# A two-block transformer step on one core: its opening in four strips of the feature axis

**Profiler page.** One profiled execution on the slowest core, in us unless ns is written; L12 is line 12 of the kernel. 1 busy time (PEld: TensorE's weight loads), 2 busy tenths in 40 slices (PEclk: granted clock), 3 DMA queues, 4 the chain that ended last, 5 costly groups with the idle time before them and its releaser, 6 DMA issues.

```text
span 1833.1 us, 24415 instructions
## 1 busy us (share of the span) xinstructions
PE 1785.5 (97%) x9432; PEld 1491.9 (81%) x9432; DVE 1193.9 (65%) x1419; ACT 813.6 (44%) x1000; POOL 422.5 (23%) x471
## 2 busy tenths in 40 slices
PE   4999999999999999999999999999999999999998
PEld 3888888887888687887899997887888877888877
DVE  6556666466889998446988962268773467456452
ACT  3222223238666865326665652265222536233351
POOL 0411111030899731002000000041105911201000
PEclk8999999999999999999999999999999999999999
DMA  8566657463334234343433343366723323542411
GB/s 328 162 192 193 186 169 213 144 213 129 103 100 135 84 133 151 118 158 97 145 102 106 111 129 104 94 192 220 157 63 118 122 94 110 128 167 92 149 46 47
DMA packets 202616, 252.27 MB, mean 138 GB/s; under 512 B 6075, under 2 KB 180955, under 8 KB 200219
## 3 DMA queue, kind: packets, MB, share of 16 engines
q1 hardware_dynamic: 183595, 171.27, 29.4%
q0 software_dynamic: 13904, 55.62, 10.5%
q10 hardware_dynamic: 5024, 24.12, 3.6%
HBM read 229.49 MB, written 21.50 MB: 137 GB/s over the span
## 4 chain that ended last, share of the span: by engine, by line
PE 80%; POOL 7%; DVE 4%; issue 3%; ACT 3%; DMA 1%; SPq 1%; ACTq 0%; POOLq 0%; DVEq 0%
PE ps L2576 24%; PE ps L2775 12%; PE ps L2791 11%; PE ps L2642 11%; POOL conv_out L554 6%; PE ps L2606 3%; PE ps L3027 2%; PE ps L2973 2%; PE ps L3188 2%; PE ps L3106 2%; DVE w_lo L1429 2%; DMA w_raw<-in_ffn_w_gate 1%; PE ps L3038 1%; POOL squares_sum L535 1%; PE ps L3088 1%
## 5 line engine op out<-in xcount | busy, mean ns | idle before, releaser
L1429 DVE TENSOR_TENSOR w_lo<-w_raw,w_hi 128x2048 fp32r<-128x2048 f32 (+1 forms) x136 | 297.8, 2190 | 337.4 <-ACT w_hi L678 324.7
L678 ACT ACTIVATE w_hi<-w_raw 128x2048 fp32r<-128x2048 f32 (+1 forms) x134 | 241.4, 1801 | 542.7 <-PE ps L2576 188.4
L2576 PE MATMUL ps<-u_hi,w_hi 128*128 128x512 f32 x656 | 258.1, 393 | 0.2 <-DVE w_lo L1429 0.2
L2576 PE MATMUL ps<-u_hi,w_lo 128*128 128x512 f32 x656 | 255.4, 389 | 0.0
L2576 PE MATMUL ps<-u_lo,w_hi 128*128 128x512 f32 x656 | 255.3, 389 | 0.0
L554 POOL TENSOR_TENSOR conv_out<-conv_out,conv_tap 128x512 f32<-128x512 f32 x106 | 168.8, 1592 | 65.1 <-ACT conv_tap L983 50.5
L2576 PEld LDWEIGHTS ps<-u_hi,w_hi 128*128 128x128 f32 x656 | 123.2, 188 | 27.4 <-issue 1.3
L2576 PEld LDWEIGHTS ps<-u_lo,w_hi 128*128 128x128 f32 x656 | 123.2, 188 | 26.2 <-issue 1.0
L2576 PEld LDWEIGHTS ps<-u_hi,w_lo 128*128 128x128 f32 x656 | 123.1, 188 | 25.8
L2642 PE MATMUL ps<-hid_hi,w_hi 128*128 128x512 f32 x352 | 138.8, 394 | 2.3 <-DVE w_lo L1429 1.6
L2642 PE MATMUL ps<-hid_hi,w_lo 128*128 128x512 f32 x352 | 137.1, 390 | 0.0
(11 more groups left out here) (610 smaller groups left out, 4145.2 us busy)
## 6 DMA issues: line engine op xcount, KB each, us to landing
w_raw<-in_w_in SPq DMA_DIRECT2D x44, 1024.0 KB, 5.2
ada_raw<-in_ada_w POOLq DMA_DIRECT2D x56, 512.0 KB, 4.8
w_raw<-in_ffn_w_gate SPq DMA_DIRECT2D x22, 1024.0 KB, 5.8
w_raw<-in_ffn_w_up SPq DMA_DIRECT2D x22, 1024.0 KB, 5.3
w_raw<-in_ffn_w_down SPq DMA_DIRECT2D x32, 704.0 KB, 4.6
ada_first<-in_ada_w SPq DMA_DIRECT2D x8, 1024.0 KB, 14.3
w_raw<-in_w_out SPq DMA_DIRECT2D x8, 1024.0 KB, 5.1
w_raw<-in_xa_wk SPq DMA_DIRECT2D x4, 1024.0 KB, 5.2
```

Of the source, the lines that this page charges most:

```text
L678: A(WHI[:, slot, 0:used], WRAW[:, slot, 0:used], ACT.Copy).then_inc(s["w_hi"], 1)
L1429: V.tensor_tensor(WLO[:, slot, 0:used], WRAW[:, slot, 0:used], WHI[:, slot, 0:used].bitcast(F32), ALU.subtract).then_inc(s["w_lo"], 1)
L2576: ins = M(PS[:, 2 * j + t, 0:n], w[:, j, at_:at_ + P], a[:, k, 0:n], start=(k == 0 and q == 0), stop=(k == KT - 1 and q == 2))
```

**Timings so far.**

| | before |
|---|---|
| time, median of 3 | 1836.15 us (1835.44 to 1837.68) |
| profiled execution, its own time | 1834.74 us |
| span of that execution | 1833.1 us |
| TensorE busy | 1785.5 us, 97% of the span |
| VectorE busy | 1193.9 us, 65% |
| ScalarE busy | 813.6 us, 44% |
| TensorE share of the chain that ended last | 80% |
| DMA moved | 252.27 MB, mean 138 GB/s |

**Task.**

```python
mod = jax.nn.silu(c) @ ada_w + ada_b            # 1024 x 9216
sh1, sc1, g1, sh2, sc2, g2, sh3, sc3, g3 = jnp.split(mod, 9, axis=-1)
u = x * (1 + sc1) + sh1                         # modulate
y = (silu(u @ w_gate) * (u @ w_up)) @ w_down    # feed-forward one
x = layer_norm(ALPHA * x + 0.5 * (1 + g1) * y, ln1_g, ln1_b)
...                                             # three more sublayers, then the second block
```

**Patch.** The feature axis of the opening is cut into four strips of two k-tiles (256 features). For each strip SyncE issues the input's columns (512 KB), the scale and shift columns of `ada_w` for these features (2 MB, in eight issues), and the two k-tiles of three weight chunks: first gate, first up and second gate (256 KB each). The next strip's issue of each kind waits until that of the strip before has landed. The four transfers of the constants move to ScalarE's queue. Per strip VectorE sums the columns, TensorE adds over the partitions and transposes the input, ScalarE modulates (twice, the rounded and the plain form; VectorE made the plain form before), and TensorE does 12 matmuls for each of the three chunks, which accumulate in six banks at once. TensorE adds the columns of the next strip half way through the third chunk's part. After the last strip the parameter columns are transposed, and the loop goes on with the second up chunk, whose load is issued behind the parameter rows. Several semaphores of later stages are merged, and later waits are renumbered; the diff leaves that out.

```diff
-ADA_FIRST = 16
+MOD_FIRST = 16
+CUTS = (0, 2, 4, 6, 8)
+STRIPS = len(CUTS) - 1
+ADA_FIRST = 8 * STRIPS
...
+        STRIP = [range(CUTS[g], CUTS[g + 1]) for g in range(STRIPS)]
+        ADI = [at(f"ada_first{g}", H0 + 20 + 8 * CUTS[g], [P, KT, 2, P * len(STRIP[g])]) for g in range(STRIPS)]
+        ACCI = [at(f"ada_first_acc{g}", T0 + 8, [P, 2, P * len(STRIP[g])]) for g in range(STRIPS)]
...
+        W3RAW = at("third_raw", T0, [P, CH])
+        W3HI, W3LO = at("third_hi", H0 + 20, [P, CH], F32R), at("third_lo", H0 + 28, [P, CH], F32R)
...
+            def first_weight(c, g):
+
+                w = I["ffn1_w_up" if c == 1 else "ffn1_w_gate"]
+                if g:
+                    sp.wait_ge(first_load[c], 16 * g)
+                if g == STRIPS - 1:
+                    done = w_load[c % 2]
+                    if c == 2:
+                        sp.wait_ge(w_load[0], 16)
+                else:
+                    done = first_load[c]
+                sp.dma_start(first_raw(c)[:, strip_columns(g)].rearrange("p (k n) -> p k n", n=256),
+                             wk8(w)[:, CUTS[g]:CUTS[g + 1], c // 2 * 256:c // 2 * 256 + 256]).then_inc(done, 16)
+
+            def first_strip(g):
+
+                cols = slice(P * CUTS[g], P * CUTS[g + 1])
+                if g:
+                    sp.wait_ge(s["x_load"], 16 * g)
+                sp.dma_start(XN[:, :, cols], I["x"][0].rearrange("(t p) d -> p t d", p=P)[:, :, cols]).then_inc(s["x_load"], 16)
                 for q in range(4):
-                    sp.dma_start(ADI[:, part, 2 * q:2 * q + 2],
-                                 wk8(I["ada_w"])[:, 2 * q:2 * q + 2, (1 - part) * D:(2 - part) * D]).then_inc(ada_first[part][q], 16)
-
-            ada_slices(0)
-            sp.dma_start(XN[:], I["x"][0].rearrange("(t p) d -> p t d", p=P)).then_inc(s["x_load"], 16)
+                    if q == 3:
+                        first_weight(0, g)
+                    if g:
+                        sp.wait_ge(ada_first[q], 32 * g)
+                    for k in (2 * q, 2 * q + 1):
+                        sp.dma_start(ADI[g][:, k], wk8(I["ada_w"])[:, k, 0:2 * D].rearrange("p (a n) -> p a n", a=2)[:, :, cols]
+                                     ).then_inc(ada_first[q], 16)
+                first_weight(1, g)
+                first_weight(2, g)
+
+            for g in range(STRIPS):
+                first_strip(g)
...
-                ada_slices(1)
-                load(0, None, 0, wk8(wg)[:, :, 0:256], True)
-                load(1, None, 0, wk8(wu)[:, :, 0:256], True)
                 parameter_rows()
-                with sp.Fori(1, CN[ph] // 2) as i:
+                load(1, None, 2, srcs[1](1))
+                with sp.Fori(2, CN[ph] // 2) as i:
...
-            for f in range(KT):
-                act.wait_ge(s["x_t"], f + 1)
-                A(X[:, f], PS[:, 6 + f % 2], ACT.Copy).then_inc(s["x_ready"], 1)
-            def first_hi(slot):
-                act.wait_ge(w_load[slot], 16)
-                A(WHI[:, slot], WRAW[:, slot], ACT.Copy).then_inc(s["w_hi"], 1)
+            def first_hi(c, g):
+                act.wait_ge(*((w_load[c % 2], 16 * (c // 2 + 1)) if g == STRIPS - 1 else (first_load[c], 16 * (g + 1))))
+                cols = strip_columns(g)
+                A(first_w(c)[0][:, cols], first_raw(c)[:, cols], ACT.Copy).then_inc(s["w_hi" if g == STRIPS - 1 else "first_hi"], 1)
+
+            def first_strip(g):
+                for f in STRIP[g]:
+                    act.wait_ge(s["x_t"], f + 1)
+                    A(X[:, f], PS[:, 6 + f % 2], ACT.Copy).then_inc(s["x_ready"], 1)
+                first_hi(0, g)
+                act.wait_ge(s["modx_ready"], g + 1)
+                for f in STRIP[g]:
+                    act.wait_ge(s["x_ready"], f + 1)
+                    scale, bias = MODX[:, f:f + 1], MOD[:, SH1 + f:SH1 + f + 1]
+                    A(UH[:, f], X[:, f], ACT.Identity, scale=scale, bias=bias).then_inc(s["uh_ready"], 1)
+                    if f >= 2:
+                        act.wait_ge(s["ul_ready"], f - 1)
+                    A(UT1[:, f % 2], X[:, f], ACT.Identity, scale=scale, bias=bias).then_inc(s["ut_ready"], 1)
+                first_hi(1, g)
+                first_hi(2, g)
...
             def ffn_act(ph):
-                with act.Fori(0, 11) as i:
-                    hi_step(ph, i, 2, 0)
+                def pair(i, gate, ahead):
+                    if ahead:
+                        hi_step(ph, i, 2, 0)
+                    else:
+                        act.wait_ge(s["w_lo"], CB[ph] + 3)
                     act.wait_ge(s["mm"], CB[ph] + 2 * i + 1)
                     act.wait_ge(s["free1"], UB[ph] + i)
-                    A(SIL[:], PS[:, 0:2], ACT.Silu).then_inc(s["free0"], 1)
+                    A(SIL[:], PS[:, gate:gate + 2], ACT.Silu).then_inc(s["free0"], 1)
                     hi_step(ph, i, 2, 1)
                     act.wait_ge(s["free1"], UB[ph] + i + 1)
                     A(HH[:, bass.ds(2 * i, 2)], HF[:], ACT.Copy).then_inc(s["hid_hi"], 1)
+
+                pair(0, 0, False)
+                pair(1, 4, True)
+                with act.Fori(2, 11) as i:
+                    pair(i, 0, True)
...
-            def ada_first_part(part):
+            def first_sums(g):
 
                 for k in range(KT):
                     if k % 2 == 0:
-                        dve.wait_ge(ada_first[part][k // 2], 16)
+                        dve.wait_ge(ada_first[k // 2], 32 * (g + 1))
                     if k == 0:
-                        ins = V.tensor_scalar(ACCI[:, part], ADI[:, part, k], SC[:, k:k + 1], None, ALU.mult)
+                        ins = V.tensor_scalar(ACCI[g][:], ADI[g][:, k], SC[:, k:k + 1], None, ALU.mult)
                     else:
-                        dve.wait_ge(s["ada_step"], 8 * part + k)
-                        ins = V.scalar_tensor_tensor(out=ACCI[:, part], in0=ADI[:, part, k], scalar=SC[:, k:k + 1],
-                                                     in1=ACCI[:, part], op0=ALU.mult, op1=ALU.add)
+                        dve.wait_ge(s["ada_step"], 8 * g + k)
+                        ins = V.scalar_tensor_tensor(out=ACCI[g][:], in0=ADI[g][:, k], scalar=SC[:, k:k + 1],
+                                                     in1=ACCI[g][:], op0=ALU.mult, op1=ALU.add)
                     ins.then_inc(s["ada_step"], 1)
+
+            def first_lo(c, g):
+
+                last = g == STRIPS - 1
+                dve.wait_ge(*((s["w_hi"], c + 1) if last else (s["first_hi"], 3 * g + c + 1)))
+                cols = strip_columns(g)
+                hi_, lo_ = first_w(c)
+                V.tensor_tensor(lo_[:, cols], first_raw(c)[:, cols], hi_[:, cols].bitcast(F32),
+                                ALU.subtract).then_inc(s["w_lo" if last else "first_lo"], 1)
+
+            def first_strip(g):
+
+                both = lambda a: a.rearrange("p (a k) -> p a k", a=2)[:, :, CUTS[g]:CUTS[g + 1]]
+                first_sums(g)
+                first_lo(0, g)
+                dve.wait_ge(s["mod_col"], 2 * CUTS[g + 1])
+                V.tensor_tensor(both(MOD[:, 0:16]), both(MODP), both(PR[:, COL["ada_b"]:COL["ada_b"] + 16]), ALU.add).then_inc(s["mod_ready"], 1)
+                dve.wait_ge(s["mod_ready"], g + 1)
+                V.tensor_scalar(MODX[:, CUTS[g]:CUTS[g + 1]], MOD[:, SC1 + CUTS[g]:SC1 + CUTS[g + 1]], 1.0, 1.0, ALU.mult,
+                                ALU.add).then_inc(s["modx_ready"], 1)
+                for f in STRIP[g]:
+                    dve.wait_ge(s["uh_ready"], f + 1)
+                    dve.wait_ge(s["ut_ready"], f + 1)
+                    V.tensor_tensor(UL[:, f], UT1[:, f % 2], UH[:, f].bitcast(F32), ALU.subtract).then_inc(s["ul_ready"], 1)
+                first_lo(1, g)
+                first_lo(2, g)
...
-                    lo_step(ph, i, 2, 0)
-                    if with_sum:
+                def pair(i, later):
+                    if later:
+                        lo_step(ph, i, 2, 0)
...
+            def mod_first(g):
+                pe.wait_ge(s["ada_step"], 8 * g + 8)
+                pe.wait_ge(s["x_ready"], CUTS[g + 1])
+                for part in range(2):
+                    for j, f in enumerate(STRIP[g]):
+                        c = 8 * part + f
+                        M(MODP[:, c:c + 1], ACCI[g][:, part, j * P:(j + 1) * P], ONE1[:, 0:1], start=True, stop=True).then_inc(s["mod_col"], 1)
+
+            def x_columns(g):
+                if g:
+                    pe.wait_ge(s["mod_ready"], g)
+                pe.wait_ge(s["x_load"], 16 * (g + 1))
+                for f in STRIP[g]:
+                    if f >= 2:
+                        pe.wait_ge(s["x_ready"], f - 1)
+                    for t in range(TT):
+                        ins = nc.tensor.transpose(PS[:, 6 + f % 2, t * P:(t + 1) * P], XN[:, t, f * P:(f + 1) * P], IDENT[:])
+                    ins.then_inc(s["x_t"], 1)
...
+                def first_part(c, g, halfway=None):
+
```

(131 more changed lines are left out.)

27 lines of the change are left out of this document (10 added, 17 removed).

**After the run.** About level: a run takes 0.22% more time than it did.

The changed kernel takes 1840.23 us (median; 1838.82 to 1841.43) against 1835.78 us for the kernel before (1835.2 to 1837.94). The ratio is 1.0022, with a 95% interval from 1.0016 to 1.0029: slower by 0.22%, some 4 us, where a gain of some 4 us was forecast.

What follows compares the result with a forecast made beforehand. TensorE was taken to bound the kernel nearly throughout, except in the opening. Third chunk 12 us earlier, less some 6.4 us idle and 1 to 2 us held transposes, left some 4: 1832.0 us, 8 in 10 between 1826.5 and 1838.0.

Steps and rivals of the forecast that it cites:

- a gain of some 4 us was forecast: Whole kernel: predicted 1832.0 us; faster by over 0.2% was given 0.55, within 0.2% 0.32, slower 0.13.
- From the end of the third chunk on nothing in the work changes, so the sum is when the second up chunk starts.: After the opening: work unchanged from the third chunk's end at 74.5 us, so only the second up chunk's start counts.
- The third chunk ends near 62 us, 12 us earlier than before.: Opening: first matmul near 16 us and about 12 us a strip end the third chunk near 62 us.
- The first matmul was put at 16 us: Start of the strips: TensorE's first matmul near 16 us, against 39.84 us in the kernel before.
- They had been put at 5.5 us: Each strip on VectorE: eight sums of 512 elements take about 5.5 us, half of those shown.
- The strips land near 42 us, and that is not the last wait.: Opening's loads: 13 MB in rows of 1 KB, the last strip landing near 42 us, with engine work ending later.
- The seam leaves TensorE idle for some 6.4 us.: Behind the last strip: transposes 0.4, copies 0.7, SiLU 1.05, split 1.94 and remainder 2.3 idle TensorE some 6.4 us.
- VectorE's remaining sums hold the column transposes for another 1 to 2 us, and the clock may fall in the gap.: Half way through the second up chunk: column transposes held 1 to 2 us; a possible clock fall, given no size.
- Of 12 us some 4 remain.: Opening's balance: of the 12 us the strips bring, some 4 us stay after the idle gap and held transposes.
- The way to the other side: Strips take 14 us each, third chunk past 70 us, idle 6.4 us on top, about 1840 us; slower: 0.13.

**Why the prediction was wrong.**

The main cause of the outcome, 1840.23 us against 1835.78, is the seam, the gap behind the strips: from 67.4 to 75.28 us TensorE does nothing but 0.4 us of parameter transposes, and the clock is low for the first matmuls behind that. Together with the strips' gain that makes the opening 2.7 us longer. With ScalarE's and VectorE's order there turned round and nothing else changed, the ratio to the kernel before went from 1.0022 to 0.9986, and with the load of the second up chunk moved ahead of the parameter rows as well, to 0.997 (1831.3 us). The strips themselves brought 7.1 us: three weight chunks were done at 67.4 us instead of 74.5. Against the forecast that is the largest miss, for 12 us had been put there, with 6.4 us for the gap.

1. **From the end of the third chunk on nothing in the work changes, so the sum is when the second up chunk starts.** Right for the work, not for the whole time. The opening accounts for 2.7 us of the 5.1 us between the two profiled spans. The rest are two stretches of half clock near 895 and 1260 us, behind pauses that the kernel before has too. The profiled execution of the kernel with the order turned round at the seam shows neither, and its span is 6.4 us shorter than that of the changed kernel, of which the opening is 3.6. Such stretches probably come and go in the kernel before as well, of which one execution alone is traced: 20 of 34 further executions of it had a granted clock of 0.992 and took 1836.9 to 1838.3 us, the others, at 0.993 or 0.994, 1835.1 to 1836.6 us.

2. **The third chunk ends near 62 us, 12 us earlier than before.** It ended at 67.4 us; this is the largest step that failed. The first matmul was put at 16 us, without a sum for it, and came at 20.33 us. VectorE's first sum began at 9.31 us, behind the constants, which landed near 7 us beside the strips' bulk instead of 3.8 us; then eight sums of 512 elements took 6.2 us. They had been put at 5.5 us, half of the sums of 1024, but one of 512 takes 0.81 us against 1.34 us for 1024 in the same view, more than half. From the start of TensorE's column sums at 15.57 us, over modulation and remainder, to the first matmul another 4.8 us passed, for which the prediction has no term. With the constants' transfers put first again, the sums began at 7.94 us, the first matmul came only 0.9 us earlier (19.44 us) and the third chunk ended 0.2 us earlier, since the sums then wait for the strip's columns; so 16 us was out of reach even then. From strip to strip it was 13.4, 12.6 and 12.6 us instead of 12: VectorE's sums, TensorE's column sums, ScalarE's modulation and VectorE's remainders follow one another as a ring, in which TensorE waits 1.4 us for the first activation remainder of each strip from the second on. No run shortened the ring, so what an end near 62 us would have brought is not measured.

3. **The strips land near 42 us, and that is not the last wait.** Right: they came at 348 GB/s and were there near 42 us, and no sum of the strips waited for a DMA.

4. **The seam leaves TensorE idle for some 6.4 us.** The mechanism was right, the size too small: 7.9 us, counted as there from the end of the third chunk. The sum of transposes, copies, SiLU, split and remainder left out the hidden product (1.2 us), which has to read the two banks before the second up chunk may write them. The remainder itself took 2.6 us instead of 2.3.

5. **VectorE's remaining sums hold the column transposes for another 1 to 2 us, and the clock may fall in the gap.** The transposes waited for nothing. The clock did fall: the 24 matmuls behind the gap took 7.35 us, 1.9 us more than at full clock. The two changed places in the sum.

6. **"Of 12 us some 4 remain."** Of 7.1 us nothing remained: 7.9 us of gap and 1.9 us of low clock against 7.1 us make the 2.7 us by which the column transposes came later. The way to the other side that the prediction named, strips of 14 us, a third chunk past 70 us and so a time of about 1840 us, was not what happened, and that its time agrees is luck: the strips took 12.6 to 13.4 us, and 67.4 us was early enough to gain, had the next chunk been ready.

Not settled is how much of the 4 us in the medians belongs to the two later stretches. The kernel before, with two subtractions more on VectorE that delay its first matmul by 2.8 us and, through a longer stretch of low clock, its column transposes by 3.9 us, took a ratio of 1.0018 (1.0009 to 1.0028) and scattered from 1838.0 to 1843.4 us. The interval, 1.7 to 5.1 us, holds the delay alone and also most of what was expected with such stretches on top (4 to 5.5 us).

**What to carry to other kernels.**

When the start of a kernel is pipelined more finely, follow the first operand behind the new pipeline as closely as the pipeline: here the work that used to hide under the second chunk's matmuls lay bare once three chunks ended together, and it took back all that the strips had brought. Put ahead of everything else on each engine what the next matmul waits for (split, product that frees a bank, remainder), and load it ahead of what nobody needs yet. Count for each accumulator bank who must read it before it is written again, and size an operation cut in half by a row of the smaller shape.

**What the runs showed of the hardware.**

The same pause of TensorE may or may not cost clock. A pause of 2.3 us, at 891 us in one kernel and at 893 us in the other, was followed by full speed in the first (0.12 us a matmul of 256 columns) and by a stretch at the lower of the two levels, 1.2 GHz instead of 2.4, in the second (0.21 us). With the order turned round at the seam, an idle time of 3.4 us there was followed by four matmuls at full clock, and the low clock (0.43 us between matmuls of 512 columns instead of 0.23) came about 1 us after work had begun again. The Trainium skill, page "TensorE: Matmul & The Clock Gate", section "What's actually happening", says that the watch on activity runs free of the kernel and does not start anew with it, so that the number of slow matmuls at the start of the same kernel differs from run to run. The traces fit that: the pause of 2.3 us had two sequels, and the first chunk of the kernel before began with six slow matmuls, or with eleven when it was delayed by 2.8 us. For measurements it means that a shift early in a long kernel need not come out at the end as it is: between profiled executions, 2.7 us at the column transposes became 5.1 us at the end of the changed kernel, and 3.9 us became 7.8 in the delayed one.

Transfers in rows of 1 KB, of 256 or 512 KB each, held 348 GB/s over 36 us, steadily. In the kernel before, the rows of 4 KB had come at about 410 GB/s, and the weight chunks, in rows of 1 KB but of 1 MB each, at 335 to 355.
